# Two rows of an expert, gathered by one transfer or by two

### What does this kernel compute?

```python
def peer(h, w_q, sub_keys, expert_u, expert_v):
    ...
    def block(xb):                      # 128 tokens
        ...
        g = jax.nn.softmax(best_s, axis=-1)
        u_sel = expert_u[idx]           # idx: (128, 8 heads, 16)
        act = jax.nn.gelu(jnp.einsum('phkd,pd->phk', u_sel, xb), approximate=False)
        coef = (g * act.astype(jnp.float32)).astype(xb.dtype)
        return jnp.einsum('phk,phkd->pd', coef, expert_v[idx])
```

### What was edited?

The table of experts becomes two, one of u and one of v rows. GpSimd issues two gathers per slot, 128 rows of 4 KB each. The gather of u waits for the dot products of the slot's last user (`dots_done`), the gather of v for its matmuls (`slot_free`). TensorE waits for the arrival of v, and VectorE waits for `slot_free` before it writes the diagonal. The first two heads' issues stand ahead of the loop.

```diff
@@ -53,7 +53,7 @@
 
 
 def mixers_and_peer(nc, x, xT, par, ln_g, ln_b, w_in, w_grp, w_out, w_ada, b_ada, norm1, w_in2,
-                    w_r, w_i, w_out2, norm2, w_q, keysT, experts, final_g, out):
+                    w_r, w_i, w_out2, norm2, w_q, keysT, expert_u, expert_v, final_g, out):
     f32, u32, f32r = mybir.dt.float32, mybir.dt.uint32, mybir.dt.float32r
     ALU, ACT, AX = mybir.AluOpType, mybir.ActivationFunctionType, mybir.AxisListType
 
@@ -258,6 +258,7 @@
         q_mm, q_copied, score_mm, score_ready = map(sem, ("q_mm", "q_copied", "score_mm", "score_ready"))
 
         arr = [sem(f"arr{r}") for r in range(RING)]
+        v_arr = [sem(f"v_arr{r}") for r in range(RING)]
         slot_free = sem("slot_free")
         pool_go = sem("pool_go")
         vec_go = sem("vec_go")
@@ -391,16 +392,30 @@
             nc.gpsimd.memset(bdi, 0.0).then_inc(bd_zero, 1)
             pool.wait_ge(w_mm, mm_count(FIRST2 + 5 * NJ - 1))
 
-            with pool.Fori(0, STEPS // 2, 1) as i:
+            def gather_pair(i, opens):
+
                 for e in range(2):
                     pool.wait_ge(idx_ready, 2 * i + e + 1)
                     pool.sem_inc(pool_go, 1)
                     for n in range(TOPK):
-                        pool.wait_ge(slot_free, 2 * TOPK * i + TOPK * e + n + 1)
+                        k = TOPK * e + n
+                        if opens and k < RING:
+                            pool.wait_ge(slot_free, k + 1)
+                        else:
+                            pool.wait_ge(dots_done, 2 * TOPK * i + (k - RING + 1))
                         pool.sem_inc(pool_go, 1)
                         nc.gpsimd.indirect_dma_start(
-                            ring[:, n % RING, :], None, experts,
+                            ring[:, n % RING, 0:DM], None, expert_u,
                             bass.IndirectOffsetOnAxis(ap=idx[:, e, n:n + 1], axis=0)).then_inc(arr[n % RING], 16)
+                        pool.wait_ge(slot_free, 2 * TOPK * i + (k + 1))
+                        pool.sem_inc(pool_go, 1)
+                        nc.gpsimd.indirect_dma_start(
+                            ring[:, n % RING, DM:], None, expert_v,
+                            bass.IndirectOffsetOnAxis(ap=idx[:, e, n:n + 1], axis=0)).then_inc(v_arr[n % RING], 16)
+
+            gather_pair(0, True)
+            with pool.Fori(1, STEPS // 2, 1) as i:
+                gather_pair(i, False)
 
 
         @block.tensor
@@ -619,6 +634,7 @@
 
                     h = e + 2
                     for n in range(TOPK):
+                        pe.wait_ge(v_arr[n % RING], t * (HEADS * TOPK // RING * 16) + 16 * (TOPK // RING * e + n // RING + 1))
                         pe.wait_ge(diag_ready, t * (HEADS * TOPK) + TOPK * e + n + 1)
                         for half in range(2):
                             last = mm(ps[half][:, :], lhsT=diag[:, n % RING, :],
@@ -1319,6 +1335,8 @@
                                 key_piece((n - 8) // 3, (n - 8) % 3)
                             else:
                                 pair_piece(n - 14)
+                        dve.wait_ge(slot_free, step * TOPK + n + 1)
+                        dve.sem_inc(vec_go, 1)
                         dve.wait_ge(gelu_done, step * TOPK + n + 1)
                         ts(diag[:, n % RING, :], ident[:, :], acts[:, e, n:n + 1], gate[:, e, n:n + 1],
                            ALU.mult, ALU.mult).then_inc(diag_ready, 1)
@@ -1382,7 +1400,7 @@
         "w_out2": k_major(a["w_out_2"][0]), "norm2": a["norm2_g_2"][0],
         "w_q": k_major(a["w_q_2"][0]),
         "keysT": a["sub_keys_2"][0].transpose(1, 3, 0, 2).reshape(P, HEADS * NKEYS),
-        "experts": np.concatenate([a["expert_u_2"][0], a["expert_v_2"][0]], axis=1),
+        "expert_u": a["expert_u_2"][0], "expert_v": a["expert_v_2"][0],
         "final_g": a["final_g_2"],
     }
     nc = bacc.Bacc("TRN2", target_bir_lowering=False, num_devices=1)
```

### Where does the old version spend its time?

One profiled execution on the slowest core, in us unless ns is written; L12 is line 12 of the kernel. 1 busy time (PEld: TensorE's weight loads), 2 busy tenths in 40 slices (PEclk: granted clock), 3 DMA queues, 4 the chain that ended last, 5 costly groups with the idle time before them and its releaser, 6 DMA issues.

```text
span 1862.7 us, 19074 instructions
## 1 busy us (share of the span) xinstructions
PE 1598.0 (86%) x4856; PEld 822.8 (44%) x4856; DVE 1501.8 (81%) x3370; ACT 427.5 (23%) x1040; POOL 749.1 (40%) x559
## 2 busy tenths in 40 slices
PE   8989999799978888887879888787888878888886
PEld 6878778677533333333333333333333333333332
DVE  5777886588768888888778888877888887888887
ACT  5223333354321211111211111121111112211111
POOL 1000000000014555655545666554556655555662
PEclk9999999899999999999989999999999999999999
DMA  8555472142239999999999999999999999999996
GB/s 305 181 215 180 160 277 95 51 169 80 91 119 393 421 421 422 422 422 421 409 400 409 422 422 422 421 402 397 413 422 422 422 422 389 422 422 422 422 422 254
DMA packets 93689, 623.97 MB, mean 335 GB/s; under 512 B 11441, under 2 KB 11441, under 8 KB 24241
## 3 DMA queue, kind: packets, MB, share of 16 engines
q0 software_dynamic: 78912, 570.46, 74.6%
q1 hardware_dynamic: 14704, 52.74, 7.8%
HBM read 621.06 MB, written 2.10 MB: 335 GB/s over the span
## 4 chain that ended last, share of the span: by engine, by line
DMA 34%; PE 30%; DVE 15%; DVEq 9%; issue 7%; ACT 4%; POOL 1%; POOLq 0%; ACTq 0%; SPq 0%
DMA arena<-in_experts,idx 32%; PE ps L624 8%; PE ps L412 6%; PE ps L413 6%; PE ps L414 6%; DVE arena L1303 5%; DVEq L1188 4%; PE ps L544 3%; DVE arena L1323 2%; POOL arena L401 1%; DVEq L1204 1%; DMA arena<-in_w_ada 1%; ACT L832 1%; PE ps L575 1%; ACT L836 1%
## 5 line engine op out<-in xcount | busy, mean ns | idle before, releaser
L624 PE MATMUL ps<-arena 128*128 128x512 f32 x2048 | 1017.0, 624 | 220.8 <-DVE arena L1323 198.7
L401 POOL DMA_INDIRECT arena<-in_experts,idx x512 | 727.9, 1422 | 767.7 <-PE ps L624 445.0
L624 PEld LDWEIGHTS ps<-arena 128*128 128x128 f32 x2048 | 356.1, 192 | 833.0 <-DVE arena L1323 548.5
L1303 DVE CUSTOM_DVE_ANT_0 arena<-arena,ada 128x1024 f32<-128x1024 f32 x512 | 627.4, 1225 | 88.6 <-DMA arena<-in_experts,idx 73.9
L832 ACT ACTIVATE arena<-arena 128x1 f32<-128x1 f32 x512 | 103.8, 203 | 1022.4 <-DVE arena L1303 1022.0
L1323 DVE TENSOR_SCALAR arena<-ident,arena 128x128 f32<-128x128 f32 x512 | 182.7, 357 | 48.0 <-ACT arena L832 43.0
L364 POOL DMA_DIRECT2D arena<-in_w_ada x24 | 12.9, 539 | 242.2 <-DVE arena L922 232.2
L412 PE MATMUL ps<-xT_hl,w_hl 128*128 128x512 f32 x192 | 78.1, 407 | 9.0 <-DVE xT_hl L886 9.0
L881 DVE TENSOR_TENSOR w_hl<-arena,w_hl 128x1024 fp32r<-128x1024 f32 x47 | 57.4, 1221 | 32.3 <-ACT w_hl L652 32.2
L413 PE MATMUL ps<-xT_hl,w_hl 128*128 128x512 f32 x192 | 76.2, 397 | 0.0
L414 PE MATMUL ps<-xT_hl,w_hl 128*128 128x512 f32 x192 | 75.9, 395 | 0.0
(11 more groups left out here) (223 smaller groups left out, 1693.3 us busy)
## 6 DMA issues: line engine op xcount, KB each, us to landing
arena<-in_w_ada POOLq DMA_DIRECT2D x24, 1024.0 KB, 5.2
arena<-in_w_in SPq DMA_DIRECT2D x44, 512.0 KB, 3.3
arena<-in_experts,idx POOLq DMA_INDIRECT x512, 14.6
arena<-in_w_out SPq DMA_DIRECT2D x14, 512.0 KB, 4.7
lnw<-in_w_in SPq DMA_DIRECT2D x8, 512.0 KB, 4.5
arena<-in_w_grp POOLq DMA_DIRECT2D x4, 1024.0 KB, 7.0
arena<-in_w_out SPq DMA_DIRECT2D x1, 4096.0 KB, 12.7
arena<-in_w_q SPq DMA_DIRECT2D x1, 4096.0 KB, 13.6
```

The source lines that it names most:

```text
L401: nc.gpsimd.indirect_dma_start(ring[:, n % RING, :], None, experts, bass.IndirectOffsetOnAxis(ap=idx[:, e, n:n + 1], axis=0)).then_inc(arr ...
L624: last = mm(ps[half][:, :], lhsT=diag[:, n % RING, :], rhs=ring[:, n % RING, DM + half * T:DM + (half + 1) * T], start=(e == 0 and n == 0) ...
L1303: nc.vector.tensor_tensor_reduce(out=urow, in0=urow, in1=h2cur, scale=1.0, scalar=0.0, op0=ALU.mult, op1=ALU.add, accum_out=dots[:, e, n:n ...
```

### What were the times without the change?

| | |
|---|---|
| time, median of 3 | 1867.18 us |
| the profiled execution's own time | 1864.53 us |
| its span | 1862.7 us |
| TensorE busy | 1598.0 us (86%) |
| VectorE busy | 1501.8 us (81%) |
| GpSimd busy | 749.1 us (40%) |
| ScalarE busy | 427.5 us (23%) |
| moved by DMA over the span | 623.97 MB |
| mean granted TensorE clock | 0.978 |

### What did the forecast say?

GpSimd was to bound the kernel: 2 x (0.94 + 0.30) + 0.9 = 3.4 us per expert against 2.53 us, 0.87 us more, over 504 experts 435 us: about 2300 us, taken as 2290 us, range 2150 to 2430.

### Faster or slower?

The kernel now needs 10.1% more time.

The changed kernel takes 2052.49 us (median of 4, 2048.47 to 2071.97) against 1867.59 us on the same chips: 185 us more; the ratio on record is 1.1011, interval 1.0941 to 1.1081 (the two medians give 1.0990). The forecast was 2290 us with 2150 as its lower bound: slower, as said, but by 185 us and not by 423. The profiled execution has a span of 2051.2 us, 188.5 us more than before.

The account below looks back on a forecast made before the run.

Parts of the forecast that it names:

- DMA gives way to GpSimd as the limit: Expert stage from 534 us: a pair of issues takes 3.4 us, so GpSimd replaces DMA (about 2.5 us per expert).
- TensorE's clock: Risk named for the changed kernel: if the clock falls while TensorE idles more, the time lies above 2290 us; no size.
- two undisturbed issues take 2.5 us: GpSimd, per expert: issues of 0.94 to 1.0 us, each next 0.30 us later, already as long as the transfer.
- the hold-up term: GpSimd issues during VectorE's dot products: every product hits one issue and costs about 0.9 us, against 0.48 us before.
- a little: Dot product falling partly into the gaps between GpSimd's issues: takes a little off the time of about 2300 us.

### Why was the prediction wrong in size and right in direction?

**The main cause is the second issue per expert on GpSimd, together with what VectorE's products add to the two.** An issue takes 0.94 us and the next begins 0.30 us later, whether it moves 8 KB rows, 4 KB rows or 64 B rows. With the 8 KB gather whole and a second gather of 64 B rows behind it the kernel took 2047 us, as long as the changed one (2052 us); with the second issue removed and every other part of the change kept it took 1906 us. Removing the second issue thus gives back 146 of the 185 us. Two undisturbed issues alone (2.48 us) would about fit into the 2.53 us that an expert took before. An issue that begins while VectorE runs a product (the 1.22 us instruction that forms 128 dot products) is held up by it, and with 0.42 us of this per expert the two take 2.90 us. With both issues kept and the products' hold-ups gone the kernel took 1939 us, 113 us less. The 146 and the 113 us overlap and don't add up.

**The step "DMA gives way to GpSimd as the limit" was right.** In the changed kernel no gap of GpSimd from the seventh issue on is longer than 0.32 us. With half the bytes DMA fell to a share of 0.62 and the time rose to 2110 us. TensorE's clock, which the prediction feared, fell from 0.978 to 0.954, but no issue waited for TensorE.

**The step "two undisturbed issues take 2.5 us" was right.** Both kinds of issue have a fastest time of 0.93 us and a gap of 0.30 us.

**The step that failed is the size of the hold-up term.** The prediction said that with GpSimd issuing nearly always every product would hit an issue, at a cost of 0.9 us. Measured are 1.104 + 1.195 - 2 x 0.94 = 0.42 us per expert. With 2 x (0.94 + 0.30) this gives 2.90 us per expert against 2.53 us before: 0.37 us more, over 512 experts 189 us, where the span grew by 188.5 us. The term has two factors, and only one was wrong:

- How often was right. An issue began inside 509 of the 512 products, and in the kernel before inside 401.
- What a hit costs was taken from two of the dearest issues, of 1.95 and 1.88 us, which had begun right behind a product's start. A held-up issue ends about 0.8 us after the product, so its cost falls the later in the product it begins; one that was already running when the product began is not touched. The 203 issues that had begun 0.1 to 0.3 us before a product took 0.94 us on average. The 178 that began 1.0 to 1.1 us into a product took 0.99 us. So a hit costs anything between 0 and 1.0 us, by the phase: 0.41 us on average in the changed kernel. The prediction gave the phase only "a little", 10 us in its sum, and it took off more than half of the term.

The kernel before already held the warning: its hold-up of 0.48 us per expert over 401 hits of 512 is 0.61 us for a hit, not 0.9. The prediction put the whole distance from 0.48 to 0.9 down to GpSimd's resting part of the time. In the changed kernel more products met an issue, each for less, and the sum above 0.94 us went from 246 to 214 us. Keeping the 0.48 us as it was would have given 2.48 + 0.48 = 2.96 us per expert, and with 0.43 us more over 504 experts about 2085 us.

That the hold-up is real, and the product its cause, was shown twice: with a product of half the length the sum fell to 58 us and the time to 1937 us; with the product's length kept and its second operand in PSUM no issue that began inside it took over 0.95 us, and the kernel took 1939 us. Other instructions of VectorE with two inputs in SBUF still held issues up there, those with one did not.

**The phase sets the price, and it was luck that it was mild here.** With rows of half the bytes as many products met an issue (511 of 512), but in the middle and not near the end: v issues took 1.40 us on average, and the kernel took 2110 us, longer than with all the bytes. Transfers landed 3.6 us after their issue instead of 6.3 us, which fits such a shift; that this is what moved it is not shown.

**A second cost was not foreseen at all.** The prediction didn't mention the wait that the change adds in VectorE's loop. With one gather and this wait the kernel took 1906 us; with one gather and without it 1867 us. With it VectorE stops for up to 5.6 us about once per pass of its loop over 32 experts, and the loads of instructions go from 50 to 91 packets. The wait itself can't hold anything up there, as the gather is issued only after the same count is reached. TensorE's added wait costs nothing measurable: without it, 1911 us. The extra loads and the stops come together, and both leave with the wait; that the lengthened loop no longer stays loaded is what fits, and no run shows it. The Trainium skill, "Runtime: NRT & Kernel Launch", section "Instruction fetch mechanics", states that a taken branch to code outside the small window held forces a load by DMA before execution goes on. By that rule the trace agrees, with 16 stops of over 3 us in the 16 passes.

**What stays open.** GpSimd never rests in the changed kernel, so the 40 us can't simply be added there: they are what the wait costs beside one gather. VectorE's stops are there too (15 of over 3 us, 71 us together), but GpSimd's gaps stay at 0.31 us at most. How much of the wait's cost is left beside two issues wasn't tried; taking the wait away there would leave the diagonal's buffer unguarded, as the u row now arrives without the matmuls being done. The kernel with the operand in PSUM, which has both the wait and the two issues, ended 33 us above the one with one gather. Two of its stretches of 100 us moved 408 and 409 GB/s at a full DMA share, where 8 KB rows moved 421. From these rows, 3% of some 1270 us is about 38 us, an estimate of what the halved packets would cost once GpSimd's hold-ups are gone; it wasn't isolated.

### What carries over to other kernels?

Before splitting a transfer issued by GpSimd, multiply the cost of one issue and its gap (here 1.24 us, at any size) by the new number of issues, and compare it with the transfer time that hides it. Price contention between two engines as the number of meetings times the mean cost of one, and read both from the trace: count how many of the one engine's instructions have a start of the other inside, and average what these cost. The dearest case is not the mean, and the mean moves with the phase. Count added waits in a long loop body as code too, and look whether loads of instructions and stops of some 5 us appear with the period of the loop.

### What did the runs show of the hardware that was not expected?

- An indirect gather of 64 rows of 64 B takes GpSimd 0.91 us to issue, one of 128 rows of 8 KB 0.94 us.
- A VectorE product with both inputs in SBUF holds up an issue that begins during it until the product's end, and the issue ends 0.78 to 0.83 us after that. With one input in PSUM the product held none of 468 up. A TENSOR_TENSOR with two inputs in SBUF (0.69 us) held one up to 1.32 us in the same kernel, a TENSOR_REDUCE of the same length with one input left it at 0.94 us.
- DMA's busy share read 0.96 at 352 GB/s and 1.02 at 401 GB/s in the same kernel. With half the bytes it read 0.62 at 175 GB/s and the time didn't fall, so the share of 0.96 was no proof that DMA was the limit.
- One wait and one count per expert in VectorE's loop cost 40 us of 1867 beside one gather.
